# Expert 30's latent rows placed by 0/1 products instead of being sent through DRAM

**Profiler page.** How to read it: one execution, slowest core, us unless ns; L and a number is a source line. 1 busy time by engine, 2 the same in 40 slices (tenths; PEclk the granted TensorE clock), 3 DMA queues, 4 the chain that set the end, 5 groups by cost and what they waited for, 6 DMA issues and landing times. The chain is left out here.

```text
span 2213.1 us, 28206 instructions
## 1 busy us (share of the span) xinstructions
PE 2082.7 (94%) x11560; PEld 1281.4 (58%) x11560; DVE 855.4 (39%) x1768; ACT 344.4 (16%) x818; POOL 165.0 (7%) x193
## 2 busy tenths in 40 slices
PE   7999989999999988998899999988899999989998
PEld 3555546565665544435555555544685478858873
DVE  2266544222222225647422222212568940224245
ACT  2255322000000002016200000000321031021000
POOL 4000000000000011000000000000112210000000
PEclk9999999999999999999999999999999999999999
DMA  9366739999999998223799999999634424434451
GB/s 310 114 261 251 305 122 354 420 421 420 421 421 421 421 405 275 85 100 125 270 421 421 420 420 420 419 420 363 229 117 140 154 84 152 152 124 133 152 171 38
DMA packets 139177, 601.53 MB, mean 272 GB/s; under 512 B 15513, under 2 KB 19298, under 8 KB 83233
## 3 DMA queue, kind: packets, MB, share of 16 engines
q1 hardware_dynamic: 129824, 585.08, 67.6%
q0 software_dynamic: 8240, 11.33, 1.7%
q10 hardware_dynamic: 976, 3.22, 0.4%
HBM read 589.58 MB, written 21.24 MB: 276 GB/s over the span
## 5 line engine op out<-in xcount | busy, mean ns | idle before, releaser
L842 PE MATMUL psum<-h_t,ring 128*128 128x256 f32 (+1 forms) x1424 | 312.4, 382 | 4.5 <-ACT ff_hid L3787 2.3
L842 PEld LDWEIGHTS psum<-h_t,ring 128*128 128x128 f32 (+1 forms) x1424 | 270.7, 191 | 46.0 <-issue 4.2
L3569 PE MATMUL psum<-ring,h_t 128*64 128x256 f32 x2016 | 235.6, 384 | 11.3 <-issue 5.8
L3569 PEld LDWEIGHTS psum<-ring,h_t 128*64 128x64 f32 x2016 | 141.8, 137 | 88.3 <-issue 14.8
L3569 PE MATMUL psum<-wide,h_t 128*64 128x256 f32 x1376 | 158.8, 382 | 6.1 <-issue 2.7
L3569 PEld LDWEIGHTS psum<-wide,h_t 128*64 128x64 f32 x1376 | 96.2, 137 | 58.7 <-issue 8.9
L445 PE MATMUL psum<-ring,h_t 128*128 128x512 f32 (+1 forms) x320 | 121.5, 540 | 2.0 <-DVE dil_v L796 2.0
L3039 PE MATMUL psum<-gates,h_row_tiles 128*128 128x256 f32 (+1 forms) x512 | 104.8, 359 | 1.3 <-DVE gates L3027 1.3
L3067 DVE TENSOR_SCALAR h_t<-psum,lane_mods 128x128 f32<-128x128 f32 x120 | 43.7, 405 | 145.4 <-PE psum L3039 145.4
L3039 PEld LDWEIGHTS psum<-gates,h_row_tiles 128*128 128x128 f32 x512 | 85.7, 190 | 20.4 <-issue 10.4
L445 PEld LDWEIGHTS psum<-ring,h_t 128*128 128x128 f32 x320 | 57.7, 193 | 62.8 <-issue 59.7
(11 more groups left out here) (729 smaller groups left out, 2860.2 us busy)
## 6 DMA issues: line engine op xcount, KB each, us to landing
ring<-in_expert_w_dram SPq DMA_DIRECT2D x183, 1024.0 KB, 20.6
wide<-in_expert_w_dram SPq DMA_DIRECT2D x134, 1024.0 KB, 21.0
ring<-in_ada_w_dram SPq DMA_DIRECT2D x40, 1024.0 KB, 9.9
ring<-in_w_in_dram SPq DMA_DIRECT2D x30, 1024.0 KB, 5.7
wide_last<-in_expert_w_dram SPq DMA_DIRECT2D x22, 1024.0 KB, 23.5
gates<-in_expert_w_dram SPq DMA_DIRECT2D x20, 1024.0 KB, 26.4
ring<-in_diff_w_in_dram SPq DMA_DIRECT2D x12, 1024.0 KB, 15.6
ring<-in_w_gate_dram SPq DMA_DIRECT2D x12, 1024.0 KB, 5.2
```

The source lines that it names most:

```text
L842: mm = k.nc.tensor.matmul(banks[i][0:h, 0:n_rhs], w[:, j, b:b + h], rhs(k0 + j), start=(k0 + j == 0), stop=(k0 + j == k_tiles - 1))
L3569: mm = nc.tensor.matmul(bank[64 * half:64 * half + SLOT, 0:256], xt[:, k0 + j, :], w[:, j, 256 * half:256 * half + 256], start=(k0 + j == ...
```

**Starting point.**

| what | value |
|---|---|
| median time, 3 runs | 2217.81 us (2215.66 to 2219.4) |
| the profiled execution's own time | 2214.47 us, its span 2213.1 us |
| busy share of the span: PE, DVE, ACT, POOL | 94%, 39%, 16%, 7% |
| granted TensorE clock | 0.986 |
| chain that ended last: DMA ring<-y_rows | 0.4% of the span |
| sends of expert 29 and 30, second layer, start | 1523.50 and 1528.49 us |
| sends, median time to landing | 6.7 us |
| sends of expert 29 and 30, first layer, start | 814.89 and 819.92 us |

**Computes.**

```python
def expert_block(args):
    xi, e = args
    return (jax.nn.silu(xi @ w1[e]) * (xi @ w3[e])) @ w2[e]

yb = lax.map(expert_block, (xb, block_e)).reshape(n_slots, d)
contrib = yb[dest] * sgate[:, None].astype(yb.dtype)
return jnp.zeros((n_tok, d), h.dtype).at[stok].add(contrib)
...
x_lat = x_lat + mod_l[5] * y[:n_lat].reshape(b, s_len, d)
```

**Patch.** For both layers, expert 30's latent rows are placed in PSUM by a second 0/1 matrix and products (`add_expert_30`), where x was placed before. x is now added by VectorE to the pair's sum (`add_x`). In the second layer expert 30 is not sent at all; in the first only its context rows are sent (`keep_context` moves the latent slots' addresses past the bound), and the context chunks alone wait for this send. One more blank send is issued at the start of each layer's experts. In the first layer's tail one of four latent squares and one of the copies of `spread_jobs` go from ScalarE to VectorE.

```diff
@@ -1814,44 +1814,65 @@
     BANKS = {0: (0, 2), 1: (4, 6), 2: (5, 7), 3: (1, 3)}
-    def __init__(self, k, n_tiles, y_chunks, rows, y_sb, gather_from, number):
+    def __init__(self, k, n_tiles, y_chunks, rows, y_sb, gather_from, send_to, number):
         self.k, self.n, self.y_chunks, self.number = k, n_tiles, y_chunks, number
-        self.y, self.slots = y_sb[:, 1, :], gather_from[:, 31:32]
-        self.place = rows[:, 1, 0:n_tiles * P]
-        self.minus, self.token = (rows[:, 1, BANK + a:BANK + b] for a, b in ((0, 2 * n_tiles), (2 * n_tiles, 2 * n_tiles + 1)))
+        self.y = {e: y_sb[:, e % 2, :] for e in (30, 31)}
+        self.slots = {e: gather_from[:, e:e + 1] for e in (30, 31)}
+        self.tiles = {30: T_LAT, 31: n_tiles}
+        self.place = {31: rows[:, 1, 0:n_tiles * P], 30: rows[:, 1, D - T_LAT * P:D]}
+        small = lambda a, n=1: rows[:, 1, BANK + a:BANK + a + n]
+        self.minus = {31: small(0, 2 * n_tiles), 30: small(16, 2 * T_LAT)}
+        self.token = {31: small(32), 30: small(33)}
+        self.rest, self.send_to, self.sent_late = (small(34), small(35)), send_to, None
+        if n_tiles > T_LAT:
+            self.sent_late = send_to[:, 30:31]
+        self.placed = Tally(k.ctx.enter_context(k.nc.semaphore(f"rows_placed{n_tiles}")))
+        self.made = {e: [(self.placed.sem, e - 29)] for e in (30, 31)}
         self.added, self.pairs = {}, {}
-    def table(self, stored):
-        k, v, n = self.k, self.k.nc.vector, 2 * self.n
+    def table(self, e, stored):
+        k, v, n = self.k, self.k.nc.vector, 2 * self.tiles[e]
         wait_for(v, now(stored))
-        chain(v, k.dve_step, v.tensor_copy(self.token, self.slots))
-        chain(v, k.dve_step, v.tensor_scalar(self.minus, self.number[:, 0:n], -float(SLOT), self.token, ALU.mult, ALU.add))
-        k.sel_made.mark(v.tensor_tensor(
-            self.place.rearrange("p (a s) -> p a s", s=SLOT), self.minus.unsqueeze(2).to_broadcast([P, n, SLOT]),
+        chain(v, k.dve_step, v.tensor_copy(self.token[e], self.slots[e]))
+        chain(v, k.dve_step, v.tensor_scalar(self.minus[e], self.number[:, 0:n], -float(SLOT), self.token[e], ALU.mult,
+                                             ALU.add))
+        self.placed.mark(v.tensor_tensor(
+            self.place[e].rearrange("p (a s) -> p a s", s=SLOT), self.minus[e].unsqueeze(2).to_broadcast([P, n, SLOT]),
             self.number[:, 0:SLOT].unsqueeze(1).to_broadcast([P, n, SLOT]), ALU.is_equal))
-        self.made = now(k.sel_made)
-    def x_first(self, x, i, h):
-        self.k.nc.tensor.matmul(self.k.psum[:, self.BANKS[i][h], :], self.k.ident[:], x[:, i, h * BANK:(h + 1) * BANK],
-                                start=True, stop=False)
+    def keep_context(self, blank_at):
+        k, v = self.k, self.k.nc.vector
+        row, past = self.rest
+        wait_for(v, blank_at)
+        chain(v, k.dve_step, v.tensor_copy(row, self.sent_late))
+        chain(v, k.dve_step, v.tensor_scalar(past, row, 4.0 * S - 0.5, float(NO_ROW), ALU.is_lt, ALU.mult))
+        chain(v, k.dve_step, v.tensor_scalar(self.sent_late, row, past, None, ALU.add))
+    def add_expert_30(self, i, h):
+        k, lanes = self.k, slice(SLOT * h, SLOT * (h + 1))
+        wait_for(k.nc.tensor, self.made[30])
+        k.nc.tensor.matmul(k.psum[:, self.BANKS[i][h], :], self.place[30][lanes, i * P:(i + 1) * P], self.y[30][lanes, :],
+                           start=True, stop=False)
     def add_last(self, *tiles, holder=None):
         k, pe = self.k, self.k.nc.tensor
-        wait_for(pe, self.made + self.weighed)
+        wait_for(pe, self.made[31] + self.weighed)
         for i in tiles:
             for h in range(2):
                 lanes = slice(SLOT * h, SLOT * (h + 1))
                 if holder is not None:
                     pe.wait_ge(*holder[self.BANKS[i][h]])
-                k.tensor_done.mark(pe.matmul(k.psum[:, self.BANKS[i][h], :], self.place[lanes, i * P:(i + 1) * P],
-                                             self.y[lanes, :], start=i >= T_LAT, stop=True))
+                k.tensor_done.mark(pe.matmul(k.psum[:, self.BANKS[i][h], :], self.place[31][lanes, i * P:(i + 1) * P],
+                                             self.y[31][lanes, :], start=i >= T_LAT, stop=True))
                 self.added[i, h] = now(k.tensor_done)
     def results(self):
@@ -1865,6 +1886,12 @@
         k, y = self.k, self.results()
         chain(k.nc.vector, k.dve_step, k.nc.vector.tensor_tensor(y[:, 0:D], y[:, 0:D], y[:, D:2 * D], ALU.add))
         self.pairs[i] = y[:, 0:D]
+    def add_x(self, i, x):
+        k = self.k
+        chain(k.nc.vector, k.dve_step, k.nc.vector.tensor_tensor(self.pairs[i], self.pairs[i], x[:, i, :], ALU.add))
     def landed(self):
@@ -2153,7 +2180,7 @@
             modulated[kt] = now(k.act_step if kt % 2 == 0 else k.dve_step)
-def spread_jobs(k, l, mods, gates, streams):
+def spread_jobs(k, l, mods, gates, streams, emptied_by=("act", "dve", "act", "dve")):
     nc = k.nc
     groups = []
@@ -2167,7 +2194,7 @@
                                               mods[:, l, at + j, s:s + 1].to_broadcast([P, P]), k.ident[:],
                                               start=True, stop=True, skip_group_check=True)
                     yield mm
-                who = ("act", "dve")[half] if l == 0 else "act"
+                who = emptied_by[2 * g + half]
                 groups.append((spread, [(who, lambda bank, who=who, to=to, half=half: copy_by(
                     k, who, to[:, half * BANK:(half + 1) * BANK], bank))]))
     return groups
@@ -3194,13 +3221,15 @@
             weighed = Weighed(k, gates_of, gates_at, slot_w, slot_w_lat, None if l else ffn_gates[0][:, BANK:D])
             k.widen_by(sb(f"wide{l}_last", [P, 4, BANK], where=tmp), [mark[1:] for mark in routed])
             xg = k.in_ring(spare[0][0], 2, D)[0:SLOT]
-            last = LastBlock(k, n_tiles, y_chunks, rows, work[4], gather_from, tables["number"])
+            last = LastBlock(k, n_tiles, y_chunks, rows, work[4], gather_from, send_to, tables["number"])
             work, inside, second_part = first_blocks(k, l, work, picks, xg, (gather, gather_block), send, weighed, routed, h_stored, control,
                                              control_at, more, x, last, spare)
             further_blocks(k, t, l, more, xg, (gather, gather_block), send, weighed, control, spare, work, by_lane,
                            first_chunk + 6 * CUT + AHEAD, inside)
             second_part()
-            k.needs[y_chunks[0]] = now(*k.y_sent, k.blank_sent)
+            k.needs[y_chunks[0]] = now(k.y_sent[1], k.blank_sent) + last.latents_sent
+            if l == 0:
+                k.needs[y_chunks[T_LAT]] = now(k.y_sent[0])
             k.pump_to = None
             k.pump()
     return last
@@ -3236,7 +3265,7 @@
     act, dve, pe = nc.scalar, nc.vector, nc.tensor
     scaled = [a[:, D * i:D * (i + 1)] for a in (k_t[:].rearrange("p a b -> p (a b)"), vt[:].rearrange("p a b -> p (a b)"))
               for i in range(2)]
-    junk = q_t[:].rearrange("p a b -> p (a b)")[:, 0:BANK]
+    junk, junk_dve = (q_t[:].rearrange("p a b -> p (a b)")[:, a:a + BANK] for a in (0, BANK))
     wait_for(nc.gpsimd, last.landed())
     late_loaded = load_late()
     load_root_table(k)
@@ -3255,14 +3284,20 @@
             last.emptied(flow.holder, i, h, nc.vector.tensor_tensor(x[:, i, c], rest[:, c], last.bank(i, h), ALU.add))
             added[i, h] = now(k.dve_evac)
-    def squares(i):
-        for h in range(2):
+    def squares(i, halves=(0, 1)):
+        for h in halves:
             wait_for(act, added[i, h])
             mean_square(k, x[:, i, h * BANK:(h + 1) * BANK], junk, ss[:, i, h:h + 1])
+    def square_on_dve(i, h):
+        part = x[:, i, h * BANK:(h + 1) * BANK]
+        wait_for(dve, added[i, h])
+        k.dve_step.mark(nc.vector.tensor_tensor_reduce(out=junk_dve, in0=part, in1=part, scale=1.0 / D, scalar=0.0,
+                                                       op0=ALU.mult, op1=ALU.add, accum_out=ss[:, i, h:h + 1]))
     def scaled_rows(t0):
         rs = ss[:, t0:t0 + 2, 0]
-        wait_for(dve, now(k.act_step))
+        wait_for(dve, now(k.act_step, k.dve_step))
         k.dve_step.mark(nc.vector.scalar_tensor_tensor(out=rs, in0=rs, scalar=1e-6, in1=ss[:, t0:t0 + 2, 1], op0=ALU.add,
                                                        op1=ALU.add))
         inverse_root(k, rs)
@@ -3299,13 +3334,14 @@
             if stream == 0:
                 normed[kt] = now(k.act_evac if who == "act" else k.dve_evac)
-    spread = spread_jobs(k, 1, mods, gates, (0,))
+    spread = spread_jobs(k, 1, mods, gates, (0,), ("act", "dve", "act", "act"))
     add_last(0)
     squares(0)
     add_last(1)
     for i in range(2):
         flow.group(*spread[i], bank=(1, 3)[i])
-    squares(1)
+    squares(1, (0,))
+    square_on_dve(1, 1)
     shift_router = router.modulate(flow)
     last.add_last(2, 3, holder=flow.holder)
```

(31 more changed lines are left out.)

**Predicted.** Bound: the chain of loads and VectorE work ending each layer's experts. Second layer gains 2.4 - 1.97, first loses 1.5 - 1.91, moved ScalarE work returns 0.6: about 0.6 us faster, 2217.0 us, range 2213.5 to 2220.0.

**Effect.** The kernel needs nearly the same time, 0.16% more.

The changed kernel took 2220.73 us (median of 20 runs, 2215.99 to 2228.33), the kernel before, measured beside it, 2217.88 us (median of 20, 2212.24 to 2219.99). The ratio is 1.0016 with a 95% interval of 1.001 to 1.0023: slower by 0.16%, some 3.5 us (the interval is 2.2 to 5.1 us, the two medians lie 2.9 us apart).

What follows compares the result with a forecast made beforehand.

Steps and rivals of the forecast that it cites:

- the path runs over the loads and VectorE's chain: End of each layer's experts: expert 30's send, then the latent-row loads, then pair 1's addition on VectorE end last, not TensorE.
- result 31 and one addition of x: VectorE work added behind pair 1's landing: 0.75 or 0.69 us plus 1.22 us, so 1.97 us second layer, 1.91 us first.
- the loads would be issued about 5 us earlier: Latent-row loads in both layers: waiting for expert 29's send, issued 5.0 us before expert 30's, lets them start about 5 us earlier.
- The step that failed: Latent-row loads land earlier by the queue's idle transfer time against 420 GB/s: some 2.4 us second layer, 1.5 us first.
- The square and the copy moved from ScalarE to VectorE: First layer's tail: moving one square and one copy off ScalarE gives back some 0.6 us.
- TensorE's part: Removed products of x give TensorE at most 1.5 to 2 us per layer; VectorE's chain takes most of that back.
- The way to the other side: Strongest contrary case: last weights hold the queue, loads land no earlier, VectorE additions cost 3.9 us, about 2221.5 us.
- both VectorE terms: Result 31 plus one addition of x behind pair 1's landing, in each of the two layers; 3.9 us in full.
- within 0.2%: Whole kernel's time changes by no more than 0.2% either way: chance 0.87; faster beyond that 0.08, slower 0.05.

**Why the prediction was wrong.**

The main cause of the 0.16% (some 3.5 us): in both layers VectorE adds x twice, 1.22 us each, after the loaded rows have landed, and that landing came no earlier although the loads were issued 5.4 and 5.6 us earlier. The first PSUM bank is added 2.06 and 1.91 us later in the two layers, counted from the start of expert 30's product with w2. With x put back into PSUM by products, result 31 again ahead of the second pair, and all else of the change kept, the kernel took 2218.12 us against 2217.64 before (ratio 0.9999, 0.9989 to 1.0009).

- That the path runs over the loads and VectorE's chain was right: result 31 and one addition of x come behind the second pair's addition (the other addition of x lies between the two pairs, where VectorE used to wait). They were put at 1.97 and 1.91 us in the second and the first layer. From the start of the second pair's addition to the bank it is 2.12 and 2.03 us longer.
- That the loads would be issued about 5 us earlier was right.
- The step that failed: the loads were to land earlier by the transfer time that the queue left idle, 2.4 us in the second layer and 1.5 in the first. Pair 0's load landed no earlier in either layer (19.26 us behind the mark instead of 19.29 in the second, 19.77 instead of 19.75 in the first), pair 1's 0.2 us earlier in the second only. With the issue put back by 5 us, pair 0's addition started at the same distance within 0.01 us in the second layer and 0.22 in the first; with 1 MB less in the queue it started 2.7 and 2.6 us earlier. The rate of the profile is the mean over 16 engines; a load is complete when the last of its pieces is. The completion signals of the second layer show the pieces of the last weights ending between 5.95 and 16.81 us behind the mark in the kernel before. The hole in the mean rate was time of the parts that were through early. The two that ended last, at 15.33 and 16.81 us, had none to give back: their pieces of the next load ended 2.50 and 2.48 us later with the late issue, 2.46 and 2.47 us with the early one, and 1 MB at 420 GB/s is 2.5 us. The Trainium skill, "DMA: Bandwidth & Descriptors", section "Why a DMA increments its semaphore by 16 and not by 1", says that the up to 16 engines of a transfer finish independently and that only the full count means that all data have landed; the 16 signals of each load in these traces agree. Which engine sends which signal the traces do not tell, so that the same engines lag from load to load is argued from the even distances of the last signals.
- The square and the copy moved from ScalarE to VectorE were to give back 0.6 us. The sum of the squares is ready 4.22 us behind the first bank instead of 4.73, 0.5 us sooner, but from the bank to the long products it is 10.40 us instead of 10.69, 0.29 us less. TensorE now ends last there: it places expert 31's rows 1.20 us ahead of the bank instead of 1.72, and its following products come later by as much. In the second layer, where this part was not changed, the same distance is 0.16 us shorter too, so that even the 0.29 us may be in part chance.
- TensorE's part, at most 1.5 to 2 us per layer, was in truth 0.3 and 0.7: expert 31's product with w2 starts 16.76 and 16.31 us behind the mark instead of 17.07 and 17.02. Without the products of x TensorE waits for each chunk of weights instead. It was rightly taken to bring nothing.
- The way to the other side that the prediction named, loads that land no earlier and both VectorE terms in full, 3.9 us, 2221.5 us, is what happened: 3.97 us later at the banks, 3.5 at the end of the stretches, 2220.73 us. The forecast weighed it too lightly: it was 2217.0 us, some 0.6 us faster, in a range that ended at 2220.0. (From 2217.8 us the terms give 2217.2 and 2221.7; the two figures stand 0.2 us too low.) The measured 0.16% lies within 0.2%, which had a chance of 0.87; that part came true although the sign was wrong.

The profiled execution of the changed kernel is 6.3 us longer than that of before. 3.5 of it lie in the two stretches, the rest is 1.6 us ahead of the first, 3.3 between them and -2.1 behind the second. That the 3.3 us come from the change is not shown. The four profiled kernels that place expert 30 have 3.1 to 4.8 us more between the stretches than the kernel before, the one with only x on VectorE 0.2 us. But the kernel with x in PSUM, which has 4.8 us there in its profiled execution, has the time of before over all its runs, within some 2 us, and the same mean granted clock (0.9839 over its 12 runs, 0.9835 over the 33 of before).

**What to carry to other kernels.**

A load issued earlier behind others on a busy queue lands earlier only by what the part of the queue that is furthest behind had idle. The mean DMA rate doesn't show that; the 16 completion signals of a load do, and so does the time from a fixed mark to the landing. Look at the tail: here a rate of 25 GB/s, near a sixteenth of the full one, stood where 15 of the 16 signals had come. Work moved off the busiest engine costs its time, less the waits that it fills, if its new engine does it behind the landing; before moving it, ask whether it could be done ahead of that landing (x was there long before the pairs).

**What the runs showed of the hardware.**

- The pieces of one load end far apart: in the kernel before, the 16 completion signals of the second layer's last 1 MB of weights came from 5.95 to 16.81 us behind the mark, while the last signals of successive loads came every 2.5 us (14.32, 16.81, 19.29). The second of the two loads of 1 MB, complete after 9.4 us when issued late, took 14.8 us when issued 5.6 us earlier, landing within 0.2 us of the same time. The Trainium skill, "DMA: Bandwidth & Descriptors", section "Latency and other measured facts", says that DMA engines 7 and 15 are usually slower than the others in traces, and puts it, as a best guess, down to the descriptor rings of DMAs that GpSimd issues. Whether it is these engines that end last here, in a queue that SyncE issues, no run shows.
- An idle gap of 4.87 us of TensorE brought the granted clock from 1.00 to 0.50, and eight matmuls of 512 columns took 3.79 instead of 1.99 us; after gaps of 2.97 and 3.04 us at the same place the clock stayed at 1.00. There 1.13 us of small products of expert 30 had shortened the gap. That the clock would have fallen without them is not shown: the gap would have been some 4.1 us (an estimate, 1.13 + 2.97), shorter than the one in which it fell.
- The attention and routing of the second layer, code that no experiment touches, got a clock of 0.93 over 1000 to 1100 us in the profiled executions of the kernel before and of the one with only x on VectorE, 0.91 in that of the one with 1 MB less, and 0.90 in those of the changed kernel, of the one with late loads and of the one with x in PSUM. The stage between the stretches differs by 3 to 5 us between these two groups, as much as the effect studied, so that the effect had to be read from marks inside the trace and from many runs.
